# The mixers' products made from split weights, with GpSimd making the lower parts alone

## The chip, the cores and the metric

The kernel runs on one core of a Trainium2 chip. The metric is the device time of one execution, in microseconds (us). The engines are TensorE (PE in the profile, its weight loads PEld), VectorE (DVE), ScalarE (ACT), GpSimd (POOL) and SyncE (SP), which issues most transfers.

## The reference, cut to what matters

Two transformer blocks on 256 tokens of 2048 channels, in float32. The change is in the first block's mixers:

```python
h = rms_norm(x, mix_norm)
(u, q, f, i, og, cx, v, o, ig, fg, gates) = split(h @ w_in)
y_a = s5_mixer(u, ...)               # a linear recurrence per channel
y_b = hgrn2_mixer(q, f, i, og, ...)  # gated linear attention, 6 heads
y_c = mlstm_mixer(cx, v, o, ig, fg)  # 4 heads
merged = (sigmoid(g_a) * (y_a @ wb[:r_a]) + sigmoid(g_b) * (y_b @ wb[r_a:r_b])
          + sigmoid(g_c) * (y_c @ wb[r_b:]))
x = x + merged @ w_out
```

Then follow a convolved feed-forward layer and the second block (pooling, attention, experts, a gated embedding), which the change leaves alone.

## The kernel before, in words

Activations lie channels by tokens, in 16 tiles of 128x256. Weights come as a stream of panels, 1 MB each (128x2048), through `ring`, which has two slots; SyncE fills a slot in two halves. A panel is 16 blocks of 128x128 and gives one 128x256 output tile in one of four PSUM banks.

There are two ways to use a panel. In `project` (L510) TensorE multiplies the panel as it lies in the ring, in float32; the trace shows two passes of 256 columns per block, 32 per panel. In the split way (`project_split`, `products`, L521 to L523) the weights are first split into a rounded upper part and the rest. Per quarter of a panel, ScalarE copies the upper part to `whi` (`high_parts`, L399), then a subtraction writes the lower part to `wlo` (`rests`, L407): GpSimd takes quarters 0 and 2, VectorE 1 and 3. TensorE then makes three products per block: `whi` by `xhi`, `whi` by `xlo`, `wlo` by `xhi`, 48 per panel. A quarter of these is called a rest below, when it is the subtraction. `whi` and `wlo` hold one panel, so ScalarE refills a quarter once TensorE has used it. Semaphores: `w_hi` counts upper parts, `w_lo_pool` and `w_lo_dve` lower ones, `quarter_used` and `panel_done` TensorE's progress. The activations are split likewise (`x_high`, `x_rest`, L431 and L437).

Before the change the split way serves everything from `wout` on. The mixers use `project`. Each engine runs its own queue, in an order written out by hand:

- Panels `u` (4), then S5 in four groups. In a group TensorE runs `s5_inputs(g)`, six panels (`q`, `f`, `i`, `og`) and `s5_outputs(g)`. VectorE makes the angles (scalars, `reduce_angle`), waits for ScalarE's sines, forms cosines, rotates the inputs out of PSUM, scans (L1146) and rotates back; then `s5_outputs`, whose result is `s5_pre`.
- Two `cx` panels, S5's `glu`, five panels during which hgrn2's gates, scans (L1177) and first decays are made.
- hgrn2's six heads: scores (L697), three panels, output. VectorE masks the scores, then makes the next head's `decays`; ScalarE's exponential; `hg_eq` on VectorE (L1024, 128x2048) and `hg_ek` on GpSimd (L2003).
- Three panels, hgrn2's norm, four panels, then mLSTM: a convolution on VectorE, `qk` products, and four heads with three gate panels each. Then three panels, a norm, four panels.
- `merge`: for each of 16 output tiles one panel for the third gate (L510) and one of branch products (L823).

Of the kernel before, what the change touches and what calls it, by code (L numbers as in the profile page):

```python
# [29 lines left out]
P = 128  # L30
# [23 lines left out]
GATES_1 = 13  # L54
GATES_HEAD = 3
# [5 lines left out]
for _name, _k in (("u", 4), ("s5", 1), ("q", 6), ("f", 6), ("i", 6), ("og", 6), ("cx", 2), ("glu", 1), ("cx2", 4),  # L61
                  ("v", 6), ("o", 6), ("if", 1), ("ga", GATES_1), ("qk", 2), ("ga2", 16 - GATES_1), ("gb", 16), ("merge", 32),
                  ("wout", 16), ("up", 2 * FT), ("down", FT), ("in2", 17), ("pool", 1), ("uq", 2),
                  ("uqr", 1), ("ukn", 2), ("ukv", 2), ("wout2", 16), ("pq", 16), ("subk", 1),
                  ("eu", NK), ("ev", NK), ("pp", 2), ("pg", 16)):
    PANELS[_name] = _n
    _n += _k
# [17 lines left out]
ML_FIRST, ML_HEADS, ML_PER_HEAD, ML_ALL = 2, 7, 3, 19 + GATES_1  # L85
# [7 lines left out]
SPLIT = ("wout", "up", "down", "in2", "wout2", "pq", "eu", "ev", "pg")  # L93
# [16 lines left out]


XQ = {name: 4 * k for k, name in enumerate(("merged", "ffn", "mix2", "y", "ffn2", "ple"))}
# [28 lines left out]
ARENA1 = 35472  # L141
# [50 lines left out]
def two_blocks_kernel(nc, xT, stream, params, consts, mixc, pT, pos, outT):  # L192
    ctx = ExitStack()
    with ctx:
# [15 lines left out]
        with nc.sbuf_tensor("hn1", [P, D * 2], F32) as hn1, nc.sbuf_tensor("spare1", [P, 4096], F32), \  # L210
                nc.sbuf_tensor("arena1", [P, ARENA1], F32) as arena1:
            pass
        with nc.sbuf_tensor("below_mixcon", [P, 8192 + 95 * T], F32), nc.sbuf_tensor("mixcon", [P, NMIX], F32) as mixcon:
            pass
# [5 lines left out]
        with nc.sbuf_tensor("arena3", [P, ARENA2 + KD * T], F32) as arena3:  # L220
            pass
        arena2 = sb("arena2", [P, ARENA2])
# [10 lines left out]
        def area(at, n, parts=P):  # L233
            assert at + n <= ARENA1, (at, n)
            return arena1[0:parts, at:at + n]

# [8 lines left out]

        def nx(n=KD):
# [3 lines left out]
        Y0, W0 = 79 * T, 95 * T  # L250
        W1 = W0 + NMIX
# [9 lines left out]
        z2, y2 = area2(0, 17 * T), area2(W1 - 4096, KD * T)  # L261
# [22 lines left out]
        s5re, s5im, s5sin, s5cos, s5tmp = s5w  # L284

# [17 lines left out]
        merged = area(24 * T, KD * T)  # L303
# [11 lines left out]
        W2 = W1 - 4096 + KD * T  # L315
# [36 lines left out]
        x_hi = sem("x_hi")  # L352
        x_lo_pool, x_lo_dve = sem("x_lo_pool"), sem("x_lo_dve")
# [8 lines left out]
        dve_step, act_step, pool_step = sem("dve_step"), sem("act_step"), sem("pool_step")  # L362
# [64 lines left out]

        def x_high(act, name, q, src, i=None):

            c = slice(4 * q * T, 4 * (q + 1) * T) if i is None else bass.ds(i * (4 * T), 4 * T)  # L430
            act.activation(xhi[:, c], src[:, c], ACT.Copy).then_inc(x_hi, 1)  # L431

        def x_rest(eng, name, src, q):

            c = slice(4 * q * T, 4 * (q + 1) * T)
            eng.wait_ge(x_hi, XQ[name] + q + 1)
            eng.tensor_tensor(xlo[:, c], src[:, c], xhi[:, c].bitcast(F32), ALU.subtract) \  # L437
# [51 lines left out]
        def _(pe):  # L489
# [9 lines left out]
            def project(n, p, src, i=None, pern=0, perp=0, norm=None):  # L499

                arrive(n, i, pern)
                if i is not None:
                    pe.wait_ge(evac_done, i * perp + (p - 3))
                elif p >= 4:
                    pe.wait_ge(evac_done, p - 3)
                for k in range(KD):
                    if norm is not None and k % 4 == 0:

                        pe.wait_ge(rms_out, 4 * norm + k // 4 + 1)
                    mm = pe.matmul(ps[:, p % 4, 0:T], slot(n, k), src[:, k * T:(k + 1) * T],  # L510
                                   start=(k == 0), stop=(k == KD - 1))
                mm.then_inc(panel_done, 1)

# [11 lines left out]
            def project_split(n, p, name, i=None):  # L525


                pe.wait_ge(evac_done, turn(i, 4, p - 3))
                for g in range(4):
                    quarter_ready(n, g, i, 4)  # L530
                    if name:
                        pe.wait_ge((x_lo_pool, x_lo_dve)[g % 2], XQ[name] // 2 + g // 2 + 1)
                    for k in range(4 * g, 4 * g + 4):
                        t = slice(k * T, (k + 1) * T)
                        mm = products(ps[:, p % 4, 0:T], k, xhi[:, t], xlo[:, t], k == 0, k == KD - 1)
# [14 lines left out]
            def project_loop(n, p, count, src, first=None):  # L550

                done = 4 if p == 0 else 0
                turns = (count - done) // 4
                for j in range(done):
                    project(n + j, p + j, src, norm=first if j == 0 else None)
                if turns > 1:
                    with pe.Fori(0, turns) as i:
                        for j in range(done, done + 4):
                            project(n + j, p + j, src, i, 4, 4)
                    done += 4 * turns  # L560
                for j in range(done, count):
                    project(n + j, p + j, src)
# [15 lines left out]
            def split_residual(n, p, name, r):  # L578

                for j in range(6):  # L580
                    project_split(n + j, p + j, name if j == 0 else None)
                square_quarter(r, nx(), KD, 0)
                with pe.Fori(0, 2) as i:
                    for j in range(6, 10):
                        project_split(n + j, p + j, None, i)
# [1656 lines left out]
```

## Time and profile before

| what | us |
|---|---|
| median of 3 runs (3989.02 to 3997.87) | 3997.83 |
| the profiled execution | 4000.5 |
| its span, first to last instruction | 3998.9 |
| mean granted TensorE clock | 0.963 |

Busy time is the time in which an engine ran something. An instruction's duration includes waiting inside the engine, so the same instruction can show different lengths. Idle time in brackets stands ahead of an instruction, with what ended it.

### The profile page before, as it was taken

How to read it: one execution, taken by the hardware profiler on the slowest of the kernel's cores; microseconds unless marked ns; L12 is line 12 of the kernel's file. 1: busy time of each engine (PE TensorE's matmuls, PEld its weight loads, DVE VectorE, ACT ScalarE, POOL GpSimd, SP SyncE). 2: the span in 40 equal slices, each digit the busy share in tenths (PEclk: the TensorE clock that was granted, in tenths of full speed). 3: DMA queues.
4: the chain of work that ended last, by engine and by line, in shares of the span. 5: the costliest groups of instructions: out<-in, count | busy, mean ns of one | idle time of the engine just before them, and what ended most of it. 6: DMA issues, size and time to landing. Idle time of an engine off the chain costs nothing. (4 is left out here: it accounts for less than half of the span.)

```text
span 3998.9 us, 68815 instructions
## 1 busy us (share of the span) xinstructions
PE 3801.5 (95%) x23400; PEld 3430.3 (86%) x23400; DVE 1796.3 (45%) x3042; ACT 1631.9 (41%) x2697; POOL 1516.2 (38%) x1077
## 2 busy tenths in 40 slices
PE   7999999999899999997978899899999999999989
PEld 6888868889899999887846899899999888888879
DVE  4644232112466665334444339844444433333344
ACT  1121121103455555554323445455444455555544
POOL 0001000002455544443301344377777555555534
PEclk9999989999899999998976899899999999999999
DMA  4443333445466665553412454477788766666645
GB/s 159 139 146 109 124 104 117 157 147 168 149 222 232 229 201 174 192 192 103 134 63 74 153 169 165 137 181 183 182 182 182 217 220 213 219 215 219 218 141 168
DMA packets 216781, 669.88 MB, mean 168 GB/s; under 512 B 56865, under 2 KB 56993, under 8 KB 214129
## 3 DMA queue, kind: packets, MB, share of 16 engines
q1 hardware_dynamic: 172512, 630.40, 48.2%
q0 software_dynamic: 44176, 38.23, 5.6%
q8 instruction: 61, 1.00, 0.1%
q14 instruction: 32, 0.25, 0.0%
HBM read 647.43 MB, written 21.10 MB: 167 GB/s over the span
## 5 line engine op out<-in xcount | busy, mean ns | idle before, releaser
L399 ACT ACTIVATE whi<-ring 128x512 fp32r<-128x512 f32 x1876 | 1177.6, 633 | 1265.4 <-PE ps L523 806.2
L407 POOL TENSOR_TENSOR wlo<-ring,whi 128x512 fp32r<-128x512 f32 x746 | 1011.1, 1356 | 1274.2 <-ACT whi L399 1272.7
L521 PE MATMUL ps<-xhi,whi 128*128 128x256 f32 x4752 | 1361.7, 287 | 73.7 <-POOL xlo L437 25.0
L522 PE MATMUL ps<-xlo,whi 128*128 128x256 f32 x4752 | 1356.9, 286 | 0.0
L523 PE MATMUL ps<-xhi,wlo 128*128 128x256 f32 x4752 | 1356.8, 286 | 0.0
L407 DVE TENSOR_TENSOR wlo<-ring,whi 128x512 fp32r<-128x512 f32 x746 | 562.1, 757 | 1073.4 <-ACT whi L399 1069.3
L521 PEld LDWEIGHTS ps<-xhi,whi 128*128 128x128 f32 x4752 | 925.1, 195 | 78.7 <-issue 49.9
L522 PEld LDWEIGHTS ps<-xlo,whi 128*128 128x128 f32 x4752 | 925.1, 195 | 0.2
L523 PEld LDWEIGHTS ps<-xhi,wlo 128*128 128x128 f32 x4752 | 924.7, 195 | 0.0
L510 PE MATMUL ps<-hn,ring 128*128 128x256 f32 x3040 | 672.2, 383 | 6.0 <-DVE hn L1030 6.0
L510 PEld LDWEIGHTS ps<-hn,ring 128*128 128x128 f32 x3040 | 582.7, 192 | 89.4 <-issue 9.2
L602 PE MATMUL ps<-whi,xhi 128*128 128x512 f32 x1376 | 537.0, 390 | 7.8 <-DVE xlo L1024 4.9
L603 PE MATMUL ps<-wlo,xhi 128*128 128x512 f32 x1376 | 536.7, 390 | 0.0
L604 PE MATMUL ps<-whi,xlo 128*128 128x512 f32 x1376 | 536.5, 390 | 0.0
L2043 POOL DMA_INDIRECT gates<-arena x256 | 414.7, 1620 | 122.5 <-issue 97.1
L1648 ACT ACTIVATE arena<-ps 128x256 f32 (+4 forms) x340 | 132.6, 390 | 659.3 <-PE ps L510 568.5
L415 DVE TENSOR_TENSOR wlo<-ring,whi 128x512 fp32r<-128x512 f32 x384 | 264.6, 692 | 288.4 <-ACT whi L399 288.4
L602 PEld LDWEIGHTS ps<-whi,xhi 128*128 128x128 f32 x1376 | 259.1, 188 | 62.2 <-issue 8.1
L604 PEld LDWEIGHTS ps<-whi,xlo 128*128 128x128 f32 x1376 | 259.1, 188 | 54.1
L603 PEld LDWEIGHTS ps<-wlo,xhi 128*128 128x128 f32 x1376 | 259.2, 188 | 53.7
L437 POOL TENSOR_TENSOR xlo<-arena,xhi 128x1024 fp32r<-128x1024 f32 x12 | 28.4, 2364 | 655.6 <-ACT xhi L431 655.6
L1024 DVE TENSOR_TENSOR arena<-arena 128x256 f32 (+8 forms) x374 | 230.7, 631 | 57.0 <-ACT arena L1648 41.7
(184 smaller groups left out, 2000.9 us busy)
## 6 DMA issues: line engine op xcount, KB each, us to landing
ring<-stream SPq DMA_DIRECT2D x1190, 512.0 KB, 4.6
gates<-arena POOLq DMA_DIRECT2D x16, 1024.0 KB, 6.0
arena<-gates POOLq DMA_DIRECT2D x32, 512.0 KB, 6.2
gates<-arena POOLq DMA_INDIRECT x256
res<-xT SPq DMA_DIRECT2D x1, 2048.0 KB, 10.3
outT<-res POOLq DMA_DIRECT2D x1, 2048.0 KB, 7.8
parked<-outT POOLq DMA_DIRECT2D x1, 2048.0 KB, 9.5
outT<-res SPq DMA_DIRECT2D x4, 512.0 KB, 5.7
```

Source lines behind the costliest of these rows:

```text
L399: act.activation(quarters(whi, g), quarters(ring[:, n % SLOTS, :], g), ACT.Copy).then_inc(w_hi, 1)
L407: eng.tensor_tensor(quarters(wlo, g), quarters(ring[:, n % SLOTS, :], g), quarters(whi, g).bitcast(F32), ALU.subtract).then_inc(done, 1)
L415: dve.tensor_tensor(quarters(wlo, g), quarters(ring[:, n % SLOTS, :], g), quarters(whi, g).bitcast(F32), ALU.subtract).then_inc((w_lo_pool ...
L510: mm = pe.matmul(ps[:, p % 4, 0:T], slot(n, k), src[:, k * T:(k + 1) * T], start=(k == 0), stop=(k == KD - 1))
L521: pe.matmul(out, whi[:, b], hi, start=start, stop=False, **kw)
L522: pe.matmul(out, whi[:, b], lo, start=False, stop=False, **kw)
L523: return pe.matmul(out, wlo[:, b], hi, start=False, stop=stop, **kw)
L602: pe.matmul(ps[:, 4 * b + g, :], hi, whi[:, w], start=first, stop=False)
L603: pe.matmul(ps[:, 4 * b + g, :], hi, wlo[:, w], start=False, stop=False)
L604: mm = pe.matmul(ps[:, 4 * b + g, :], lo, whi[:, w], start=False, stop=end)
L1024: return dve.tensor_tensor(out, a, b, op)
L2043: pool.indirect_dma_start(gates, bass.IndirectOffsetOnAxis(ap=place[:, c:c + 1], axis=0), weight[:, c:c + 1], None, compute_op=ALU.add).th ...
```

## The change

All panels of the mixers that used `project` take the split way, and so do the branch products: 95 + 16 = 111 panels. In the mixers GpSimd makes all four rests of a panel (`rests_all`, `rests_alone`); in `merge`, from its third panel on, VectorE and GpSimd share them as elsewhere. ScalarE makes all upper parts (`read_ahead` issues those of the next split panel ahead of each copy out of PSUM). The normalised input and the branch outputs are split too (`x_high`, `x_rest` for `hn`; `yhi`, `ylo`). `hg_ek` moves from GpSimd to VectorE. The next group's angles move ahead of the wait for `s5_y`, and the sines ahead of a group's last panel. All 16 `ga` panels now lie before `qk`: hgrn2's heads take four panels each, one is left after hgrn2's norm; mLSTM's heads take two. The input `x` is loaded again by GpSimd during `merge`, because its place is used meanwhile. The memory of the mixers is laid out anew for the extra tiles.

The core of the diff:

```diff
-GATES_1 = 13
-GATES_HEAD = 3
+GATES_1 = 16
+GATES_HEAD = 2
...
-ML_FIRST, ML_HEADS, ML_PER_HEAD, ML_ALL = 2, 7, 3, 19 + GATES_1
+ML_FIRST, ML_HEADS, ML_PER_HEAD, ML_ALL = 2, 7, 4, 19 + GATES_1
...
-SPLIT = ("wout", "up", "down", "in2", "wout2", "pq", "eu", "ev", "pg")
+SPLIT = ("u", "q", "f", "i", "og", "cx", "cx2", "v", "o", "if", "ga", "gb", "merge", "wout", "up", "down", "in2", "wout2", "pq", "eu", "ev", "pg")
...
+def split_after(n):
+
+    return min(m for m in range(n + 1, NPANELS) if is_split(m))
...
-        def rests_both(dve, n, i=None, per=0):
+        def rests_all(eng, n, i=None, per=0):
 
 
             for g in range(4):
-                dve.wait_ge(w_hi, turn(i, 4 * per, 4 * split_index(n) + g + 1))
-                dve.tensor_tensor(quarters(wlo, g), quarters(ring[:, n % SLOTS, :], g), quarters(whi, g).bitcast(F32),
+                eng.wait_ge(w_hi, turn(i, 4 * per, 4 * split_index(n) + g + 1))
+                eng.tensor_tensor(quarters(wlo, g), quarters(ring[:, n % SLOTS, :], g), quarters(whi, g).bitcast(F32),
                                   ALU.subtract).then_inc((w_lo_pool, w_lo_dve)[g % 2], 1)
...
+            def project_loop(n, p, count, name=None):
+
+                for j in range(count):
+                    project_split(n + j, p + j, name if j == 0 else None)
...
-                project(n, OUT["gc"] + m, hn1, i, 8, 4)
-                arrive(n + 1, i, 8)
+                project_split(n, OUT["gc"] + m, None, i, 8, 4)
                 if m == 0:
-                    pe.wait_ge(S["yc_done"], 1)
+                    pe.wait_ge(y_lo, 3)
                 if m >= 2:
 
                     pe.wait_ge(S["branch_read"], m - 1 if i is None else i * 4 + (m - 1))
-                for k in range(KD):
-                    part = 0 if k < 4 else 1 if k < 10 else 2
-                    mm = pe.matmul(ps[:, 4 + 2 * (m % 2) + part // 2, (part % 2) * T:(part % 2 + 1) * T], slot(n + 1, k),
-                                   yt(k), start=k in (0, 4, 10), stop=k in (3, 9, 15), skip_group_check=True)
-                mm.then_inc(panel_done, 1)
+                for g in range(4):
+                    quarter_ready(n + 1, g, i, 8)
+                    for k in range(4 * g, 4 * g + 4):
+                        part = 0 if k < 4 else 1 if k < 10 else 2
+                        mm = products(ps[:, 4 + 2 * (m % 2) + part // 2, (part % 2) * T:(part % 2 + 1) * T], k, yhi(k), ylo(k),
+                                      k in (0, 4, 10), k in (3, 9, 15), skip_group_check=True)
+                    mm.then_inc(quarter_used if g < 3 else panel_done, 1)
...
             normalise(0, res, hn1, "mix", KD)
+            for q in (1, 3):
+                x_rest(dve, "hn", hn1, q)
...
+            def angles(g):
+
+                for j in range(4):
+                    L(ts(s5ang[:, j * T:(j + 1) * T], mc("tidx", T), s[2][:, 4 * g + j:4 * g + j + 1], None, ALU.mult))
+                tell("s5_angle", reduce_angle(s5ang, s5turn))
+
+            dve.wait_ge(x_lo_pool, XQ["hn"] // 2 + 2)
+            angles(0)
             for g in range(4):
...
+                if g < 3:
+                    angles(g + 1)
...
+                tell("hg_ek", tt(hd.rearrange("p (l t) -> p l t", t=T), hd.rearrange("p (l t) -> p l t", t=T),
+                                 hk[:, h * T:(h + 1) * T].unsqueeze(1).to_broadcast([P, 8, T]), ALU.mult))
...
+            for c, (k, n) in enumerate(Y_PARTS):
+                dve.wait_ge(y_hi, c + 1)
+                dve.tensor_tensor(ylo(k, n), yt(k, n), yhi(k, n).bitcast(F32), ALU.subtract).then_inc(y_lo, 1)
...
+            def gather(m, i=None):
+
+                rests(dve, PANELS["merge"] + 2 * m + 2, i, 8)
+                merge(m, i)
+                rests(dve, PANELS["merge"] + 2 * m + 3, i, 8)
+
             for m in range(4):
...
+            def read_ahead(n, p, count):
+
+
+                for j in range(count):
+                    if split_after(n + j) <= n + j + 2:
+                        high_parts(act, split_after(n + j))
+                    act.wait_ge(panel_done, n + j + 1)
+                    evac.link(fn(z[:, (p + j) * T:(p + j + 1) * T], ps[:, (p + j) % 4, 0:T], ACT.Copy))
+
+            def read_mixers(j, count):
+                read_ahead(ml_panel(j), ZC + j, count)
...
+            high_parts(act, PANELS["u"])
             root(0)
+            for q in range(4):
+                act.wait_ge(rms_out, q + 1)
+                x_high(act, "hn", q, hn1)
...
+            def sines(g):
+                act.wait_ge(S["s5_angle"], g + 1)
+                step.link(fn(s5tmp, s5ang, ACT.Sin, scale=0.5))
+                tell("s5_sin", fn(s5sin, s5ang, ACT.Sin))
+
+            read_ahead(PANELS["u"], 0, 3)
+            sines(0)
+            read_ahead(PANELS["u"] + 3, 3, 1)
             for g in range(4):
-                act.wait_ge(S["s5_angle"], g + 1)
-                step.link(fn(s5tmp, s5re, ACT.Sin, scale=0.5))
-                tell("s5_sin", fn(s5sin, s5re, ACT.Sin))
-                read_outputs(PANELS["q"] + 6 * g, ZQ + 6 * g, 6, z, ZQ + 6 * g)
+                n, p = PANELS["q"] + 6 * g, ZQ + 6 * g
+                read_ahead(n, p, 5)
+                if g < 3:
+                    sines(g + 1)
+                read_ahead(n + 5, p + 5, 1)
                 act.wait_ge(S["s5_pre"], g + 1)
-                tell("s5_gelu", fn(yt(g), s5tmp[:, 0:T], ACT.Gelu_apprx_tanh))
-            read_outputs(ml_panel(0), ZC, ML_FIRST, z, ZC)
...
+            read_mixers(ML_FIRST, 1)
...
+            read_mixers(ML_FIRST + 1, ML_HEADS - ML_FIRST - 3)
 
             def decay(h):
                 act.wait_ge(S["hg_exp"], h + 1)
                 tell("hg_decay", fn(hd, hd, ACT.Exp))
 
             decay(0)
-            read_outputs(ml_panel(ML_HEADS - 2), ZC + ML_HEADS - 2, 2, z, ZC + ML_HEADS - 2)
+            read_mixers(ML_HEADS - 2, 2)
...
+                read_mixers(j, 2)
                 if h + 1 < HG:
                     decay(h + 1)
-                j = ML_HEADS + ML_PER_HEAD * h
-                read_outputs(ml_panel(j), ZC + j, ML_PER_HEAD, z, ZC + j)
...
+            gates(GATES_HEAD * MH + 3, 1)
+            for k in range(2):
+                step.link(fn(zt(ZGA + 8 * k, 8), zt(ZGA + 8 * k, 8), ACT.Sigmoid))
+            gates(GATES_HEAD * MH + 4, 16 - GATES_HEAD * MH - 4)
+            for k in range(2):
+                ins = fn(zt(ZGB + 8 * k, 8), zt(ZGB + 8 * k, 8), ACT.Sigmoid)
+                step.link(ins) if k == 0 else tell("sig_ab", ins)
+            act.wait_ge(S["yc_done"], 1)
+            for k, n in Y_PARTS:
+                fn(yhi(k, n), yt(k, n), ACT.Copy).then_inc(y_hi, 1)
...
+                high_parts(act, PANELS["merge"] + 2 * m + 1, i, 8)
+                act.wait_ge(panel_done, turn(i, 8, PANELS["merge"] + 2 * m + 1))
...
                 evac.link(fn(mg[3 + m % 2], ps[:, (OUT["gc"] + m) % 4, 0:T], ACT.Sigmoid))
+                high_parts(act, PANELS["merge"] + 2 * m + 2, i, 8)
...
-            ek = Count(pool, S["hg_ek"])
-            for h in range(HG):
-                pool.wait_ge(S["hg_eq"], h + 1)
-                ek.link(pool.tensor_tensor(hd.rearrange("p (l t) -> p l t", t=T), hd.rearrange("p (l t) -> p l t", t=T),
-                                           hk[:, h * T:(h + 1) * T].unsqueeze(1).to_broadcast([P, 8, T]), ALU.mult))
...
+            def rests_alone(n, count):
+
+                turns = count // 4 if count >= 8 else 0
+                if turns:
+                    with pool.Fori(0, turns) as i:
+                        for j in range(4):
+                            rests_all(pool, n + j, i, 4)
+                for j in range(4 * turns, count):
+                    rests_all(pool, n + j)
+
+            rests_all(pool, PANELS["u"])
+            for q in (0, 2):
+                x_rest(pool, "hn", hn1, q)
+            rests_alone(PANELS["u"] + 1, 3)
+            rests_alone(PANELS["q"], PANELS["glu"] - PANELS["q"])
+            rests_alone(PANELS["cx2"], PANELS["qk"] - PANELS["cx2"])
+            rests_alone(PANELS["gb"], 18)
+            rests_loop(pool, PANELS["merge"] + 2, 16)
+            pool.wait_ge(S["yc_done"], 1)
+            pool.dma_start(res[:], xT).then_inc(x_back, 16)
+            rests_loop(pool, PANELS["merge"] + 18, 14)
             for q in (0, 2):
```

## Rows read from the trace of the kernel before

**Rows 1.** The page: each engine's busy time with its share and instructions.
```profile
PE 3801.5 (95%) x23400; PEld 3430.3 (86%) x23400; DVE 1796.3 (45%) x3042; ACT 1631.9 (41%) x2697; POOL 1516.2 (38%) x1077
```

**Rows 2.** Windows: stretch, length, busy us (instructions) by engine, granted clock, DMA share, GB/s.
```profile
65.30:243.60 178.30, 175.88 (x884) 151.18 (x881) 116.66 (x127) 26.61 (x41) 0.00 (x0) 0.99 0.42 141
300.10:467.80 167.70, 155.00 (x826) 137.93 (x827) 71.27 (x135) 18.36 (x28) 22.56 (x5) 1.00 0.34 113
467.80:525.70 57.90, 51.13 (x238) 44.68 (x237) 28.80 (x37) 8.56 (x11) 0.00 (x0) 0.97 0.43 146
560.70:691.00 130.30, 130.30 (x581) 109.12 (x581) 20.31 (x37) 11.23 (x26) 0.00 (x0) 0.96 0.35 117
691.00:725.70 34.70, 34.70 (x162) 30.54 (x162) 13.39 (x11) 12.91 (x12) 0.00 (x0) 1.00 0.41 138
725.70:940.00 214.30, 214.30 (x995) 188.41 (x994) 31.83 (x75) 12.97 (x24) 6.62 (x4) 1.00 0.45 152
1100.00:1500.00 400.00, 400.00 (x3336) 400.00 (x3335) 244.63 (x384) 229.54 (x349) 202.77 (x155) 1.00 0.67 221
```

**Rows 3.** Timeline, GpSimd and VectorE where both work: start, us, instruction, [idle <-releaser].
```profile
2434.28 1.30 POOL L407 TENSOR_TENSOR wlo<-ring,whi 128x512 fp32r<-128x512 f32 x1 [2.76 <-ACT whi L399]
2434.43 3.30 DVE L1024 TENSOR_TENSOR arena<-arena 128x2048 f32<-128x2048 f32 x1
2436.01 2.85 POOL L407 TENSOR_TENSOR wlo<-ring,whi 128x512 fp32r<-128x512 f32 x1 [0.43 <-ACT whi L399]
...
2148.58 2.34 POOL L437 TENSOR_TENSOR xlo<-arena,xhi 128x1024 fp32r<-128x1024 f32 x1 [57.48 <-ACT xhi L431]
2149.82 1.57 DVE L1027 TENSOR_SCALAR arena<-arena 128x128 f32<-128x128 f32 x2
```

**Rows 4.** Groups by line in 1100:1500, VectorE reading PSUM: busy us, mean ns.
```profile
L1030 DVE SCALAR_TENSOR_TENSOR arena<-ps,par,arena 128x254 f32<-128x254 f32 x70 | 33.7, 481 | 10.2
```

**Rows 5.** Timeline, one of S5's four groups on VectorE, and TensorE beside it.
```profile
72.94 1.23 DVE L1030 SCALAR_TENSOR_TENSOR arena<-arena 128x1024 f32<-128x1024 f32 x1 [2.34 <-ACT arena L1648]
...
110.36 1.52 DVE L1027 TENSOR_SCALAR arena<-mixcon,arena 128x256 f32<-128x256 f32 x4
...
121.46 1.23 DVE L1030 SCALAR_TENSOR_TENSOR arena<-arena 128x1024 f32<-128x1024 f32 x1 [3.62 <-ACT arena L1648]
...
123.45 2.48 DVE L1024 TENSOR_TENSOR arena<-ps,arena 128x1024 f32<-128x1024 f32 x2
...
131.00 5.77 DVE L1146 TENSOR_TENSOR_SCAN arena<-arena 128x256 f32<-128x256 f32 x8
136.81 7.52 DVE L1024 TENSOR_TENSOR arena<-arena 128x1024 f32<-128x1024 f32 x6
...
111.58 41.71 PE L510 MATMUL ps<-hn,ring 128*128 128x256 f32 x192
```

**Rows 6.** Timeline, S5's glu products, hgrn2's scans and first scores.
```profile
257.42 7.07 PE L668 MATMUL ps<-arena,ring 128*128 128x256 f32 x32
...
278.18 7.76 DVE L1177 TENSOR_TENSOR_SCAN arena<-con,arena 128x64 f32<-128x64 f32 x24 [2.46 <-ACT arena L1648]
...
300.07 3.81 PE L697 MATMUL ps<-arena 128*128 128x128 f32 x32 [0.83 <-POOL arena L2003]
```

**Rows 7.** Timeline, decays of hgrn2's second head, VectorE and ScalarE.
```profile
308.90 2.51 DVE L1024 TENSOR_TENSOR arena<-arena 128x128 f32<-128x128 f32 x12
...
312.73 1.91 ACT L1648 ACTIVATE arena<-arena 128x2048 f32<-128x2048 f32 x1 [12.81 <-DVE arena L1027]
...
314.74 2.29 DVE L1024 TENSOR_TENSOR arena<-arena 128x2048 f32<-128x2048 f32 x1 [2.11 <-ACT arena L1648]
```

**Rows 8.** Timeline, mLSTM heads and what follows them: TensorE and ScalarE.
```profile
588.20 20.89 PE L510 MATMUL ps<-hn,ring 128*128 128x256 f32 x96
...
671.33 1.48 ACT L1648 ACTIVATE arena<-arena 128x1536 f32<-128x1536 f32 x1 [6.06 <-DVE arena L1024]
...
719.33 7.74 ACT L1648 ACTIVATE arena<-arena 128x2048 f32<-128x2048 f32 x4
```

More of the change, by code:

```diff
@@ L221, in two_blocks_kernel, with within @@
             pass
+        def within(name, at, n, dt):
+            with nc.sbuf_tensor("below_" + name, [P, at], F32), nc.sbuf_tensor(name, [P, n], dt) as a:
+                pass
+            return a
+        Y0 = 79 * T + NMIX
+        W1 = Y0 + KD * T
+        mixcon = within("mixcon", 79 * T, NMIX, F32)
+        with nc.sbuf_tensor("mhl", [P, 2 * KD * T], F32R) as mhl:
+            mhi, mlo = (mhl[:, k * KD * T:(k + 1) * KD * T] for k in range(2))
+        yhi_most, yhi_last = within("yhi_most", 32 * T, 15 * T, F32R), within("yhi_last", W1 + 6 * T, T, F32R)
+        ylo_all = within("ylo_all", Y0, KD * T, F32R)
         arena2 = sb("arena2", [P, ARENA2])
@@ L301, in two_blocks_kernel, with yhi, ylo @@
         mden = area(W1 + 5640, T)
-        merged = area(24 * T, KD * T)
+        merged = zt(ZGA, KD)
+        Y_PARTS = ((0, 8), (8, 7), (15, 1))
+        def yhi(k, n=1):
+            return yhi_most[:, k * T:(k + n) * T] if k < 15 else yhi_last[:]
+        def ylo(k, n=1):
+            return ylo_all[:, k * T:(k + n) * T]
+        hn1 = zt(ZGB, KD)
         mg = [area(W1 + k * T, T) for k in range(6)]
@@ L628, in _ @@
             sum_squares(0, hn1, KD)
-            project_loop(PANELS["u"], 0, 4, hn1, first=0)
+            project_loop(PANELS["u"], 0, 4, "hn")
             pe.wait_ge(S["s5_bcopied"], 1)
@@ L793, in gates @@
             def gates(j, count):
-                project_loop(PANELS["ga2"] + j, ZGA + GATES_1 + j, count, hn1)
+                project_loop(PANELS["gb"] + j, ZGB + j, count)
             for h in range(MH):
@@ L1126, in quad @@
                 return a.rearrange("p (t c) -> p t c", c=T)
+            def angles(g):
[4 more added lines that the diff above has]
+            angles(0)
             for g in range(4):
-                for j in range(4):
-                    L(ts(s5re[:, j * T:(j + 1) * T], mc("tidx", T), s[2][:, 4 * g + j:4 * g + j + 1], None, ALU.mult))
-                tell("s5_angle", reduce_angle(s5re, s5im))
                 dve.wait_ge(S["s5_sin"], g + 1)
@@ L1152, in _ @@
                 tell("s5_state", tt(s5im, s5im, s5tmp, ALU.add))
+                if g < 3:
+                    angles(g + 1)
                 dve.wait_ge(S["s5_y"], g + 1)
-                tell("s5_pre", stt(s5tmp[:, 0:T], zt(ZU + g), pc("s5_d", g), ps[:, 4, 0:T], ALU.mult, ALU.add))
+                if g:
+                    dve.wait_ge(S["s5_gelu"], g)
+                tell("s5_pre", stt(s5pre, zt(ZU + g), pc("s5_d", g), ps[:, 4, 0:T], ALU.mult, ALU.add))
             dve.wait_ge(S["s5_sig"], 4)
@@ L1310, in _ @@
                 for m in range(4, 8):
-                    merge(m, i)
+                    gather(m, i)
                 for c in cs:
-                    c.leave(3)
+                    c.leave(2)
+            for m in range(12, KD - 1):
+                gather(m)
+            merge(KD - 1)
             x_rest(dve, "merged", merged, 1)
@@ L1827, in _ @@
             tell("ml_og", fn(zt(ZO, 6), zt(ZO, 6), ACT.Sigmoid))
-            gates(GATES_HEAD * MH + 3, 32 - GATES_1 - GATES_HEAD * MH - 3)
-            for k in range(4):
-                ins = fn(zt(ZGA + 8 * k, 8), zt(ZGA + 8 * k, 8), ACT.Sigmoid)
-                step.link(ins) if k < 3 else tell("sig_ab", ins)
+            gates(GATES_HEAD * MH + 3, 1)
[8 more added lines that the diff above has]
+                fn(yhi(k, n), yt(k, n), ACT.Copy).then_inc(y_hi, 1)
             def gate(m, i=None):
-                act.wait_ge(panel_done, PANELS["merge"] + 2 * m + 1 if i is None else i * 8 + (PANELS["merge"] + 2 * m + 1))
+                high_parts(act, PANELS["merge"] + 2 * m + 1, i, 8)
+                act.wait_ge(panel_done, turn(i, 8, PANELS["merge"] + 2 * m + 1))
                 if m >= 2:
@@ L2119, in _layout @@
     at += 8
[L2120 to L2121 removed]
+    put("ga", _columns(w[:, at:at + D]))
     put("gb", _columns(w[:, at + D:at + 2 * D]))
```

112 lines of the change are left out of this document (43 added, 69 removed).

## The prediction

> **What bounds the kernel now.** I read the page first. TensorE is busy for 95% of the span [rows 1], so its work is the budget and the other engines count only where they make it wait. An average over stages hides where that is, so the windows come next [rows 2]. In `merge` and in mLSTM's heads TensorE is busy the whole time. S5 leaves it about 2 us idle in 178, and hgrn2's heads 13 in 168. So it sets the pace nearly everywhere before the change, and a cheaper panel seems to be worth its full difference.
>
> *The cheaper panel.* The 192 instructions of six float32 panels take 41.71 us [rows 5], which is 6.95 a panel; `merge` agrees with 214.3/31 = 6.91 [rows 2]. In the stretch of split panels 3336 instructions, 48 to a panel, take 400 us: 5.76 a panel, 1.44 a quarter. The granted clock is 1.00 there, the 2.4 GHz level, as in most of the mixers [rows 2], so the clock gives no difference. 111 panels by 1.19 are 132 us of possible gain.
>
> *What stands against it.* The timeline shows what a rest does to VectorE [rows 3]. A rest alone takes GpSimd 1.30 us. The 128x2048 product that overlaps one takes VectorE 3.30 us, and the same shape alone 2.29 [rows 7]; the next rest, queued behind that product, takes 2.85. A TENSOR_SCALAR of two at 0.29 each becomes 1.57 beside a GpSimd subtraction. So an operation of VectorE on data in SBUF and a rest shut each other out, and a meeting costs VectorE about 1.0 us. An operation with one operand in PSUM is not held: 70 of them average 0.48 us beside the rests of that stretch [rows 4]. Before the change GpSimd is idle in the mixers but for `hg_ek` (0 in S5, 22.56 us in hgrn2's heads [rows 2]). After it, it makes a rest for every quarter, one each 1.44 us at TensorE's pace. Four rests take 5.2 us undisturbed, just under the panel's 5.76; disturbed, they don't fit.
>
> The Trainium skill ("SBUF — State Buffer", Who interferes with whom) says that a VectorE instruction with two SBUF inputs contends with a GpSimd instruction that reads SBUF. The trace agrees for the products above. It would put the scans of S5 and hgrn2, which have two such inputs, among the operations that are held, as the sum below does; without that the sum is that of rival one.
>
> **The change part by part**, in the order of time, against the profiled execution's own 4000.5 us.
>
> *Entry.* Four `u` panels become 1.19 cheaper each, but S5's first inputs wait for the transfer and the preparation of its own panel anyway, so that gain is not counted. Splitting `hn` adds subtractions of 2.34 us on GpSimd [rows 3], one or two of them ahead of the first products: 0 to 4.7. I take +3.
>
> *S5's four groups.* One takes 178.3/4 = 44.6 us now. TensorE's share after: 44.6 − 41.7 = 2.9 around the panels, at most 6.8 with waits on VectorE, and 6 x 5.76 = 34.6, so 37.5 to 41.4. VectorE's own chain through a group [rows 5]: from the angles (110.36) to the end of the last rotation (136.81 + 7.52 = 144.33) it is 34.0, 3.6 of that waiting for the sines, and an operation out of PSUM, `s5_pre`, ahead of it, 0.5 as in [rows 4]: 34.5. Moving the angles ahead of `s5_y` takes them out of the wait for TensorE, but the next group's state still needs them, the sines and the 22.9 us behind them, in this order on one engine. Before, this fits into 44.6. Now 24 rests fall into it. They are free during the sines (3.6) and the four products out of PSUM (5.0), which covers about four; some 20 are met, at 1.0 each. The group becomes 34.5 + 20 = 54. From the first group's cosines (72.94) to the window's end (243.6) were 170.7; after, three groups of 54 and a last one from its cosines to its output, 22.9 + 20 + 4 = 47, make 209: +38. Bounds: TensorE's pace (4 x 41.3 − 7 = 158, −13), and every rest met, +48. Two `cx` panels: −2.
>
> *hgrn2's preparation* (35.6 us, from the end of the glu products, 257.42 + 7.07 = 264.5, to the scores at 300.07 [rows 6]). VectorE's chain sets it, not the five panels. Up to the logarithm about four rests are met (+4), in the scans and first decays (7.76 + 3.8) about eight (+8); then the fifth panel's upper parts stand behind the exponential on ScalarE's queue (+3). Sum +15; bounds +3 (the last alone) and +18.
>
> *hgrn2's heads.* 167.7/6 = 28.0 us each, of which three panels are 20.9 and the rest of TensorE's work 7.1. With four split panels TensorE needs 23.0 + 7.1 = 30.1. The chain after: scores and values 4.5, two panels to 16. Beside them the mask, then the decays: 2.51 for twelve products [rows 7] and 1.2 of small steps, all SBUF to SBUF. In 3.75 us of such short work nearly every 0.4 us meets a rest, so I take 12.3 in place of 3.75, and the exponential (1.91) ends near 20.4. Then `hg_eq` and `hg_ek` (now also on VectorE, 2.29 each) hold GpSimd while the fourth panel's rests are due: 20.4 + 0.6 for an upper part + 4 x 1.30 + 2 x 2.29 = 30.8, last quarter's products 1.44, output 2.6: about 35. Five heads by 6.9 and a little of the sixth: +36. Bounds: +13 (TensorE's pace) and +45 (each of the 16 rests costs 1.0 beyond the 1.44, less the waits that already hold them).
>
> *467.8 to 525.7.* Norm, reciprocal and convolution on VectorE set this; TensorE has one panel where it had four. −1.5, from −4 to +3.
>
> *mLSTM's heads and three panels* (130.3 us, TensorE always busy). VectorE is busy for 20 us in 130, so rests meet little. Two panels a head instead of three cheapened: 20.89 [rows 8] becomes 11.5, −9.4 four times; three later panels −3.6; ScalarE's square, which already waits 6.06 us for VectorE [rows 8], now shows, +2.3. Sum −39; bounds −41 and −32.
>
> *691.0 to 725.7.* Six panels stand here now, 34.6 us, which is the old length; ScalarE's root and sigmoids (1.48 and the like, 7.74 for the last four [rows 8]) now stand in a queue that also makes upper parts, so upper parts come late, and `yhi` and `ylo` follow the last: +10, from +5 to +14.
>
> *`merge`.* 31 panels by 1.15: −36. The rests are shared here, as in the stretch that shows 5.76. The reload of `x`, 2 MB on GpSimd's queue with 15 panels still to go, hides, but its issue delays rests: +2. Bounds −38 and −30.
>
> Sum: +3 + 38 − 2 + 15 + 36 − 1.5 − 39 + 10 − 34 = +25.5, so 4026. The profiled execution lies 2.7 above the median of 3997.83, so the forecast is 4023.
>
> **The rivals.**
> 1. *Scans are not held, and meetings are fewer.* No scan overlaps GpSimd's work before, so no row excludes it. S5 loses four meetings a group and some pauses (−5 x 4), hgrn2 four more: −24, about 3999.
> 2. *The other side: the rests find their gaps.* GpSimd runs ahead into VectorE's pauses, and arbitration favours the short operations, so that TensorE sets S5 and the heads. For it: VectorE is busy only 117 of 178 us in S5 [rows 2]. Against it: the chain there is serial, so its pauses are those at its ends. All low bounds, with some stalls: 0 − 13 − 2 + 3 + 13 − 4 − 39 + 8 − 36 = −70, about 3928. It decides if a group stays below 42 us and a head below 31.
> 3. *GpSimd becomes the pace.* If a met rest takes it 2.3 us (between 1.30 and 2.85 [rows 3]), a panel takes 9.2, an S5 group 6 x 9.2 + 6.8 = 62 and a head 36.8 + 7.1 = 44: +32 and +45 over the forecast, of which half seems a fair reading, since not all are met: about 4062.
>
> **How the numbers follow.** The meeting of rests and VectorE is shown; how many happen is the guess. Forecast 0.45, rival one 0.18, rival two 0.28, rival three 0.09. A difference under 0.3% (12 us) is about what a measurement of this kernel cannot tell from none. The forecast's own range is 4000 to 4045, so a part of it, 0.05, and most of rival one are "same": faster 0.31, same 0.19, slower 0.50. Both signs are likely, so the range of 8 in 10 reaches from 3932, into rival two, to 4060.
>
> **What would show it.** S5's group period near 54 against 41; scans longer than 0.72 us each if held; the rest's mean in the mixers well above 1.30; TensorE's share in S5 down to about 75%; a head near 35; mLSTM's heads near 17 and `merge` at 5.76 a panel. If the first and fifth fail, the forecast is wrong by the sign.

## The result, and the profile of the changed kernel

The changed kernel takes 4028.28 us (median of five runs, 4016.74 to 4037.9) against 3997.83 before: 1.008 of it, 95% interval 1.0057 to 1.0104. It is slower by 30 us, with the forecast at 4023.

The profiled execution took 4035.5 us. The table gives each stage between two TensorE instructions: S5 from the start of its first inputs to the end of its last outputs, the heads from the start of the first scores to the end of the last output, and so on.

| stage | before | after | difference | forecast |
|---|---|---|---|---|
| up to S5's first inputs | 63.2 | 62.2 | −1.0 | +3 |
| S5's groups | 180.3 | 212.0 | +31.7 | +38 |
| `cx`, glu products | 20.9 | 18.6 | −2.3 | −2 |
| hgrn2's preparation | 35.6 | 53.0 | +17.4 | +15 |
| hgrn2's heads | 167.9 | 216.1 | +48.2 | +36 |
| up to mLSTM's scores | 87.9 | 89.3 | +1.4 | −1.5 |
| mLSTM's heads, three panels | 131.8 | 92.2 | −39.6 | −39 |
| last gate panels, `merge` | 252.4 | 230.9 | −21.5 | −24 |
| everything later | | | +0.6 | 0 |

Panels also changed their stage: hgrn2's heads hold 24 instead of 18, the stretch up to mLSTM's scores four instead of seven, mLSTM's heads with the three panels 11 instead of 15, and five gate panels stand ahead of `merge` instead of four. So +48.2 and −39.6 are not costs and gains of the split way alone.

The windows of the changed kernel, for the same stages (length, busy us of TensorE, its weight loads, VectorE, ScalarE and GpSimd, granted clock, DMA share, GB/s), answer to [rows 2]; the first line is S5 before the change, in the limits of the table:

```profile
63.20:243.60 180.40, 177.95 (x897) 152.59 (x897) 118.62 (x131) 26.61 (x41) 0.00 (x0) 0.98 0.43 142
...
62.20:274.30 212.10, 166.21 (x1281) 153.89 (x1282) 190.53 (x131) 84.86 (x141) 170.91 (x99) 0.90 0.39 124
345.90:562.00 216.10, 182.75 (x1404) 178.23 (x1405) 128.34 (x140) 76.81 (x130) 141.62 (x96) 0.93 0.37 117
651.30:743.50 92.20, 90.05 (x625) 81.23 (x626) 21.19 (x40) 39.08 (x71) 58.28 (x47) 0.94 0.41 135
743.50:974.40 230.90, 219.70 (x1794) 217.31 (x1792) 107.91 (x149) 116.88 (x183) 117.11 (x88) 0.99 0.53 177
```

TensorE is busy for 166 of 212 us in S5, where it had been busy for 178 of 180. VectorE's busy time there went from 119 to 191 us, though its work in S5 is the same. In mLSTM's heads and in `merge` TensorE is still busy nearly throughout (90 of 92 and 220 of 231 us), and there the cheaper panels show. Its mean granted clock fell from 0.98 to 0.90 in S5 and from 1.00 [rows 2] to 0.93 in hgrn2's heads.

The timeline of one S5 group (start, us, instruction, idle ahead of it) answers to [rows 5]. First VectorE:

```profile
132.24 1.22 DVE L1029 TENSOR_TENSOR arena<-ps,arena 128x1024 f32<-128x1024 f32 x1
133.50 2.20 DVE L1029 TENSOR_TENSOR arena<-arena 128x1024 f32<-128x1024 f32 x1
135.73 13.15 DVE L1158 TENSOR_TENSOR_SCAN arena<-arena 128x256 f32<-128x256 f32 x8
148.92 13.25 DVE L1029 TENSOR_TENSOR arena<-arena 128x1024 f32<-128x1024 f32 x6
```

then GpSimd, and ScalarE at the start of the group:

```profile
133.32 31.28 POOL L436 TENSOR_TENSOR wlo<-ring,whi 128x512 fp32r<-128x512 f32 x17
...
121.08 2.15 ACT L1682 ACTIVATE arena<-arena 128x1024 f32<-128x1024 f32 x2 [10.95 <-DVE arena L1032]
123.26 2.19 ACT L420 ACTIVATE whi<-ring 128x512 fp32r<-128x512 f32 x4
```

The eight scans take 13.15 us where they took 5.77, the six products 13.25 instead of 7.52. GpSimd runs 17 rests without a gap in 31.28, 1.84 each. The two alternate: an operation of VectorE, a rest, and so on. ScalarE's sines wait 10.95 us for the angles, and the next group's first upper parts stand behind them.

hgrn2's second half of a head shows the other pattern (VectorE, ScalarE, GpSimd, TensorE), which answers to [rows 7]:

```profile
428.45 10.58 DVE L1029 TENSOR_TENSOR arena<-arena 128x128 f32<-128x128 f32 x12
...
442.36 5.56 DVE L1029 TENSOR_TENSOR arena<-arena 128x2048 f32<-128x2048 f32 x2 [2.11 <-ACT arena L1682]
...
440.35 1.91 ACT L1682 ACTIVATE arena<-arena 128x2048 f32<-128x2048 f32 x1 [2.56 <-DVE arena L1032]
442.29 2.19 ACT L420 ACTIVATE whi<-ring 128x512 fp32r<-128x512 f32 x4
...
443.00 9.74 POOL L436 TENSOR_TENSOR wlo<-ring,whi 128x512 fp32r<-128x512 f32 x5 [4.12 <-ACT whi L420]
...
445.92 0.35 PE L532 MATMUL ps<-xhi,whi 128*128 128x256 f32 x1 [3.32 <-POOL wlo L436]
449.11 0.58 PE L532 MATMUL ps<-xhi,whi 128*128 128x256 f32 x1 [0.96 <-POOL wlo L436]
```

Twelve small products that took 2.51 take 10.58. ScalarE stands idle for 2.56 us on the exponential's operand while the first quarters of `whi` are free again, and makes four upper parts back to back only after the exponential. The rests that follow meet `hg_eq` and `hg_ek`, and TensorE waits.

### The profile page after: what moved, and what is told of

Read it like the earlier page. It is cut to its first block and busy times, and to the rows that moved or that the text cites. A ratio compares the mean times of both kernels' runs of the same rounds, so it can differ in the third digit from the quotient of the medians.

```text
span 4033.8 us, 74230 instructions
## 1 busy us (share of the span) xinstructions
PE 3712.3 (92%) x25176; PEld 3421.5 (85%) x25176; DVE 2019.0 (50%) x3113; ACT 1901.2 (47%) x3146; POOL 2056.1 (51%) x1458
## 5 line engine op out<-in xcount | busy, mean ns | idle before, releaser
L420 ACT ACTIVATE whi<-ring 128x512 fp32r<-128x512 f32 x2320 | 1452.6, 633 | 1649.8 <-PE ps L534 1152.8
L532 PE MATMUL ps<-xhi,whi 128*128 128x256 f32 x6016 | 1738.7, 289 | 160.9 <-POOL wlo L436 57.4
L428 POOL TENSOR_TENSOR wlo<-ring,whi 128x512 fp32r<-128x512 f32 x806 | 1090.0, 1353 | 1360.8 <-ACT whi L420 1360.7
L533 PE MATMUL ps<-xlo,whi 128*128 128x256 f32 x6016 | 1725.2, 287 | 0.0
L534 PE MATMUL ps<-xhi,wlo 128*128 128x256 f32 x6016 | 1724.1, 287 | 0.0
L532 PEld LDWEIGHTS ps<-xhi,whi 128*128 128x128 f32 x6016 | 1173.1, 195 | 180.4 <-issue 111.4
L533 PEld LDWEIGHTS ps<-xlo,whi 128*128 128x128 f32 x6016 | 1174.4, 195 | 0.2
L534 PEld LDWEIGHTS ps<-xhi,wlo 128*128 128x128 f32 x6016 | 1173.2, 195 | 0.0
L436 POOL TENSOR_TENSOR wlo<-ring,whi 128x512 fp32r<-128x512 f32 x324 | 484.5, 1520 | 298.3 <-ACT whi L420 294.1
L1029 DVE TENSOR_TENSOR arena<-arena 128x256 f32 (+8 forms) x380 | 334.5, 894 | 53.6 <-ACT arena L1682 39.4
L1682 ACT ACTIVATE arena<-arena 128x256 f32<-128x256 f32 (+7 forms) x122 | 88.6, 727 | 147.3 <-DVE arena L1032 89.6
```

Of the source, the lines that this page charges most:

```text
L420: act.activation(quarters(whi, g), quarters(ring[:, n % SLOTS, :], g), ACT.Copy).then_inc(w_hi, 1)
L428: eng.tensor_tensor(quarters(wlo, g), quarters(ring[:, n % SLOTS, :], g), quarters(whi, g).bitcast(F32), ALU.subtract).then_inc(done, 1)
L436: eng.tensor_tensor(quarters(wlo, g), quarters(ring[:, n % SLOTS, :], g), quarters(whi, g).bitcast(F32), ALU.subtract).then_inc((w_lo_pool ...
L532: pe.matmul(out, whi[:, b], hi, start=start, stop=False, **kw)
L533: pe.matmul(out, whi[:, b], lo, start=False, stop=False, **kw)
L534: return pe.matmul(out, wlo[:, b], hi, start=False, stop=stop, **kw)
```

## The experiments

Two accounts of the loss were put against each other: the meetings of rests and VectorE (the forecast's), and the place of upper parts on ScalarE's queue, behind sines and exponentials that wait for VectorE. Both can hold, each in its own stage or together in one. Times of one run stand without an interval, and two executions of the same work differ by up to 12 us in one stretch (see the stretch up to mLSTM's scores below); so the argument goes by stage lengths, which come from the trace of each run.

**thin.** The rests nearly without length; most of each lower part keeps old values.

```diff
-                            rests_all(pool, n + j, i, 4)
+                            make(n + j, i, 4)
...
+                    pool.tensor_tensor(quarters(wlo, g)[:, 0:16], quarters(ring[:, n % SLOTS, :], g)[:, 0:16], quarters(whi, g)[:, 0:16].bitcast(F32), ALU.subtract).then_inc((w_lo_pool, w_lo_dve)[g % 2], 1)
```

> GpSimd's rests of the mixers' panels (after the first u panel, up to the last ga panel) cover 16 of their 512 columns; the other columns of the lower parts are left as they were. Order, queues and waits stay. If the meetings of rests and VectorE cost the time: S5's group falls from 52.2 to 38-42 us, hgrn2's preparation (glu to the first scores) from 53 to about 38, a head from 37.6 to about 31, in all some 100 us less, about 3925. If ScalarE's order (upper parts queued behind sines and exponentials) costs it: those pauses of TensorE stay and the whole is 4000 or more.

Measured: 3948.39 us. S5's group 37.7, preparation 43.9, a head 31.2. S5 has become shorter than before the change (160.9 against 180.3), at the pace of TensorE:

```profile
62.00:222.90 160.90, 149.85 (x1281) 145.66 (x1282) 117.79 (x128) 85.21 (x141) 39.98 (x100) 0.97 0.51 167
```

So 80 us of the median (87 of the profiled 4035.5) hang on the rests. The preparation falls less than expected: 9 us. TensorE waits there 4.75 us ahead of the fifth panel, until ScalarE has made the exponential, four upper parts and a copy, so ScalarE's order holds part of it.

**zero.** GpSimd fills instead of subtracting.

```diff
+pool.memset(quarters(wlo, g).bitcast(F32), 0.0)
```

> The same panels, but GpSimd writes zeros over each whole 128x512 quarter of the lower parts instead of the subtraction; so it reads nothing from SBUF and the lower parts' products add nothing. If any work of GpSimd on SBUF shuts VectorE out, VectorE's scans and products in S5 stay longer than alone (scan above 0.72, product of 1024 above 1.23 us) by as much as the filling takes. If only GpSimd's reading does, they have their own lengths again and the stages are those of the thin run, 3925 or so, unless the filling takes longer than 1.44 us a quarter. The Trainium skill (SBUF - State Buffer, Who interferes with whom) states the second.

Measured: 3926.31 us; group 37.7, preparation 39.9, head 30.5. Of the 22 us below thin, 12 lie in the stretch up to mLSTM's scores (77.5 against 89.3), where nothing was changed. The timeline of its S5, VectorE and GpSimd:

```profile
84.33 1.42 DVE L1158 TENSOR_TENSOR_SCAN arena<-arena 128x256 f32<-128x256 f32 x2
85.78 7.52 DVE L1029 TENSOR_TENSOR arena<-arena 128x1024 f32<-128x1024 f32 x6
93.34 1.74 DVE L1032 TENSOR_SCALAR arena<-mixcon,arena 128x256 f32<-128x256 f32 x4
95.11 1.75 DVE L1032 TENSOR_SCALAR arena<-arena 128x1024 f32<-128x1024 f32 x2
...
87.17 0.53 POOL L2070 MEMSET wlo<- 128x512 f32 x1 [0.99 <-ACT whi L420]
88.53 0.53 POOL L2070 MEMSET wlo<- 128x512 f32 x1 [0.83 <-ACT whi L420]
```

Fills of 0.53 us lie wholly within the six products, which take 7.52 us, to the hundredth what they take alone [rows 5]. So a fill, which only writes, doesn't hold a product or a scan (0.69 us for all 32 of S5's scans, as before the change). The TENSOR_SCALARs are held a little: 1.74 for four that take 1.52 alone, 1.75 for two that take 1.42. The Trainium skill ("SBUF — State Buffer", Who interferes with whom) says both: a product of two SBUF inputs contends with GpSimd's reads only, and copies and tensor_scalars can take the shared pair of ports whole. The trace agrees.

**halves.** Each rest as two subtractions of 256 columns.

> GpSimd makes each of its rests as two subtractions of 256 columns. If a meeting costs VectorE the rest of the subtraction under way, each met operation is held about 0.5 us instead of 1.0, a scan takes about 1.2 instead of 1.61; but GpSimd, let in once per operation of VectorE, gets half a rest each time, so TensorE waits longer for lower parts: S5's group between 46 and 56. If a meeting has a fixed price, the scans stay at 1.6 and S5's group grows to 60 and more.

Measured: 4027.76 us; groups 50.6, 51.6 and 47.4, heads unchanged at 37.7; S5 as a whole 212.8, since its first outputs come 8 us later. Its groups by form in a stretch of S5 (busy us, mean ns):

```profile
L441 POOL TENSOR_TENSOR wlo<-ring,whi 128x256 fp32r<-128x256 f32 x16 | 18.7, 1166 | 0.0
L1163 DVE TENSOR_TENSOR_SCAN arena<-arena 128x256 f32<-128x256 f32 x8 | 8.4, 1052 | 0.3
L1034 DVE TENSOR_TENSOR arena<-arena 128x1024 f32<-128x1024 f32 x8 | 12.6, 1573 | 0.3
```

A scan is held 0.36 us instead of 0.92, a product 0.35 instead of 0.95. A subtraction alone takes 1.29 us in the changed kernel's trace and one of 256 columns 0.74 here, so the hold is 0.34 to 0.39 us less than the subtraction in both. The price of a meeting follows the length of the subtraction, as it does if an operation waits for what is left of it, and is not a fixed sum. The whole gains nothing clear: GpSimd is let in once per operation and now gets half a rest for it.

**late_exp.** ScalarE's exponential behind the third panel's copy.

```diff
-                read_mixers(j, 2)
+                read_mixers(j, 3)
                 if h + 1 < HG:
                     decay(h + 1)
-                read_mixers(j + 2, ML_PER_HEAD - 2)
+                read_mixers(j + 3, ML_PER_HEAD - 3)
```

> In hgrn2's heads ScalarE makes the next head's exponential after the third panel's copy instead of the second's, so the fourth panel's upper parts no longer stand behind it. If this order costs time there: TensorE's pause of 3.3 us and the next of 1.0 ahead of the fourth panel go, hg_eq and hg_ek end some 6 us sooner against the panels, and a head falls from 37.6 to 32-34: 20 to 30 us less, about 4003. If only the meetings set the head, it stays at 37 and the time at 4028 within 5.

Measured: 4010.18 us (4003.48 to 4017.84), 1.0031 of the kernel before (1.0020 to 1.0041). A head takes 32.3 to 33.8 and the heads together 195.2. Four panels of a head run in 23.28 us, TensorE's own pace; what waits now is the scores, 2.53 us:

```profile
437.16 1.91 ACT L1682 ACTIVATE arena<-arena 128x2048 f32<-128x2048 f32 x1
439.10 1.16 ACT L420 ACTIVATE whi<-ring 128x512 fp32r<-128x512 f32 x2
...
445.36 5.44 PE L701 MATMUL ps<-arena 128*128 128x128 f32 x32 [2.53 <-DVE arena L1237]
```

One step moved in ScalarE's order is worth 21 of the 48 us by which the heads grew, with all rests and all meetings kept. That doesn't make the order the larger of two separate costs: in thin, with the order as it is and the meetings all but gone, the heads take 185.8, which is 30 less. The meetings make the exponential late, and the order lets this reach TensorE; either remedy alone removes most of the loss. Some 13 of the 48 come of the six more panels even at TensorE's pace, the low bound of the prediction; zero's heads, at 181.8, are near it.

**late_sines.** The same move in S5: the sines behind the sixth panel's copy.

> In S5 ScalarE makes the next group's sines after the sixth panel's copy, so the next group's first upper parts are made ahead of the sines. If ScalarE's order costs time there: the first panel starts 2.8 us sooner after the inputs and a group shortens by 2 to 4, 10 us in all. If VectorE's own chain with its meetings sets the group: no less than 52, since the sines come no sooner, perhaps 1 us more because rests start earlier and are met more.

Measured: 4038.07 us; groups 52.4 to 53.6, S5 213.8. So this place in ScalarE's order costs nothing in S5: the group is VectorE's chain.

**ek_pool.** `hg_ek` back on GpSimd, behind the rests of a head's third panel.

> hg_ek goes back to GpSimd, placed behind the rests of a head's third panel; the rest as in the changed kernel. If the heads wait for VectorE, taking 3.2 us off it saves up to 3 a head, 4010. If GpSimd's product, 4.5 us in the kernel before, only keeps the fourth panel's rests waiting as long as VectorE's did, a head stays at 37 to 39 and the time at 4028 within 10.

Measured: 4058.63 us; a head takes 41.0, the preparation 57.3. Both expectations were too low. GpSimd (first two rows) and TensorE:

```profile
459.33 4.49 POOL L2087 TENSOR_TENSOR arena<-arena 128x2048 f32<-128x2048 f32 x1 [5.85 <-DVE arena L1029]
463.90 4.98 POOL L436 TENSOR_TENSOR wlo<-ring,whi 128x512 fp32r<-128x512 f32 x4
...
465.31 0.55 PE L532 MATMUL ps<-xhi,whi 128*128 128x256 f32 x1 [8.11 <-POOL wlo L436]
```

GpSimd waits 5.85 us for `hg_eq` with the fourth panel's rests queued behind, then multiplies for 4.49; TensorE waits 8.11. Against this place in GpSimd's queue, `hg_ek` on VectorE is worth 3.4 us a head.

**s5_float.** Only `u` and S5's 24 panels in float32.

> Only u and S5's 24 panels are projected in float32; hgrn2's, mLSTM's and merge's stay split. If each stage's loss is its own: S5 falls from 212 to about 181 and hgrn2's preparation and heads stay at 53 and 216: about 32 less, 3997 to 4004. If the loss moves on (a late start paid back), hgrn2's stages grow and less than 15 is gained.

Measured: 4007.83 us, 20 less than the median of the changed kernel and 28 less than its profiled execution; S5 179.4, preparation 53.3, heads 216.2. So the losses of the stages are separate.

**late_split.** All panels up to `ga` in float32; `gb` and `merge` split.

```diff
-SPLIT = ("u", "q", "f", "i", "og", "cx", "cx2", "v", "o", "if", "ga", "gb", "merge", ...
+SPLIT = ("gb", "merge", ...
```

> u, q, f, i, og, cx, v, o, if and ga are projected in float32 as before the change; gb and merge stay split, and the new order of panels and steps stays. No rest is made before mLSTM's heads. If the meetings are the loss: S5 212 to about 181, preparation 53 to 36, heads 216 to 6 x 34.9 = 209 (four panels of 6.95 and 7.1), cx +2, so 53 less than 4028: about 3975. If the new order itself costs (angles, sines, hg_ek on VectorE, four panels a head), S5 and the preparation stay above 190 and 45 and the time above 4000.

Measured: 3977.22 us (3974.36 to 3979.24), 0.9964 (0.9953 to 0.9974). Windows of S5 and the heads:

```profile
64.10:243.40 179.30, 176.92 (x897) 151.77 (x897) 118.56 (x131) 25.73 (x41) 0.00 (x0) 0.99 0.43 143
300.10:509.60 209.50, 196.70 (x1020) 174.65 (x1020) 82.89 (x141) 20.69 (x34) 0.00 (x0) 1.00 0.37 121
```

The preparation takes 35.6. The new order of angles, sines and `hg_ek` costs nothing beside float32 panels. With four panels a head in either way, the split way makes the heads only 6.6 us longer (216.1 against 209.5), where at TensorE's pace 24 cheaper panels would have saved 29.

**late_split_order.** The same with the panels' order of before: 13 `ga` panels ahead of `qk`, three panels a head.

> As late_split, but with the panels' order of before: 13 ga panels ahead of qk, three panels a head, three ga and sixteen gb panels split around mLSTM's heads. From before: 19 gate panels by 1.19 and merge by 36 less, ScalarE's late upper parts after the heads 11 and the reload 2 more: 46 less than 3998, about 3952. If the gain of split panels there came only from moving ga panels forward, it stays within 20 of 3998.

Measured: 3957.58 us (3951.39 to 3958.65), 0.9914 (0.9895 to 0.9932), 6 above the expectation. It is 20 less than late_split, of which three more split panels explain about 4: the new places of the panels cost time of their own. Ahead of `qk` TensorE waits 6.8 us here, 27.5 in late_split and 28.7 in the changed kernel.

**order_early_y.** One more `ga` panel ahead of `qk`, and `yhi` ahead of the last gate panel; the edit stands against late_split_order.

```diff
-GATES_1 = 13
+GATES_1 = 14
...
-            gates(GATES_HEAD * MH + 4, 32 - GATES_1 - GATES_HEAD * MH - 4)
+            gates(GATES_HEAD * MH + 4, 32 - GATES_1 - GATES_HEAD * MH - 5)
+            act.wait_ge(S["yc_done"], 1)
+            for k, n in Y_PARTS:
+                fn(yhi(k, n), yt(k, n), ACT.Copy).then_inc(y_hi, 1)
+            gates(31 - GATES_1, 1)
```

> From late_split_order (3957.6): one more ga panel goes ahead of qk, where TensorE waits for VectorE anyway, and ScalarE copies the branches' upper parts ahead of the last gate panel. If TensorE's waits in these two places are what is left of the change's cost, the panel saves 5.8 and the wait of 6.8 ahead of merge falls below 2: 3946 to 3950. If the clock after the pause moves instead, the stretch before mLSTM's heads changes by up to 11 either way.

Measured: 3959.39 us (3958.03 to 3959.69), 0.9915: nothing gained on late_split_order, where 3946 to 3950 was expected. Fewer panels cover mLSTM's norm now, so ScalarE's wait for it leaves TensorE idle for 7.86 us in place of 6.81, and the stretch before mLSTM's scores grew by 3.4.

**order_16.** All 16 `ga` panels in float32 ahead of `qk`, three a head, two split panels in each of mLSTM's heads, `yhi` early.

> As order_early_y, but all 16 ga panels in float32 ahead of qk, three a head, so ten panels stand in the stretch where VectorE makes hgrn2's norm and mLSTM's convolution, and mLSTM's heads take two panels. Against order_early_y two float32 panels more (13.9) in a stretch that is then full, two split ones less (11.5): +2 if the clock is the same. If TensorE, busier there, comes to qk at a higher granted clock, qk's products take 17 in place of 29 and the time is 3936 to 3942.

Measured: 3948.76 us (3946.82 to 3956.45), 0.9896 of the kernel before (0.9874 to 0.9917), the lowest time here of a kernel that leaves no work out; its interval overlaps that of late_split_order. TensorE waits 3.3 us ahead of `qk` and takes 19.2 for its products (22.6 with the small products behind them), the first 6 at the lower level of the clock and the rest at 2.4 GHz; I had expected 17 and 3936 to 3942. The wait ahead of `merge` is 2.73. Windows of its S5, its heads, and the stretch around `qk`:

```profile
64.40:243.70 179.30, 176.91 (x897) 151.76 (x897) 118.54 (x131) 25.75 (x41) 0.00 (x0) 0.99 0.43 142
300.20:468.40 168.20, 155.22 (x827) 138.16 (x828) 82.69 (x140) 18.39 (x28) 0.00 (x0) 1.00 0.34 113
530.00:566.00 36.00, 31.58 (x125) 18.14 (x123) 3.66 (x9) 14.66 (x29) 0.00 (x0) 0.91 0.25 82
```

## Why the forecast held, step by step

The total is nearer than its parts. The stages of the profiled execution add to +34.9 where +25.5 was summed: the entry and S5 came out 10 below their terms, hgrn2's preparation and heads 15 above, and these errors cancel in part. That is luck.

*Entry* (+3, −1.0): the first products start 1.9 us later, as forecast, but from there to S5's first inputs it takes 2.9 less. The cheaper `u` panels, whose gain was not counted, give it back.

*S5* (+38 forecast, +31.7 measured): the step held. VectorE's chain became the group, 52.2 us where 54 was forecast. From the cosines to the end of the rotation it takes 37.9 to 38.8 instead of 22.9. Some 20 operations of a group are held, as counted, but at 0.9 us each instead of 1.0, and the sines' wait of 3.62 fell to between 1.8 and 3.1 us; VectorE has no other pause in these groups. (By the same sum the bound with every rest met is +56 and not +48; nothing hangs on it.) Scans are held (1.64 us each with their gaps against 0.72), so rival one is out. That the meetings cause it is shown by thin and zero, and late_sines speaks against ScalarE's order.

*hgrn2's preparation* (+15, +17.4): the sum held; its three items were 4, 8 and 3 and came out as 2.9, 7.8 and 6.7. The first is right by luck. Four operations are held there, as counted, but in thin and zero, where rests don't hold them, the scans still begin 2.5 us late: four upper parts and a copy stand between two activations on ScalarE's queue for 2.46 us. The second held: eight of the 24 scans are held, as counted, 16 not. The last item was too small: TensorE waits 10.07 us for the fifth panel, whose upper parts stand behind the exponential and whose rests then meet `hg_eq` and `hg_ek`, which I had charged in the heads but not here:

```profile
335.74 0.55 PE L532 MATMUL ps<-xhi,whi 128*128 128x256 f32 x1 [10.07 <-POOL wlo L436]
```

How much of this item is meetings stays open. It is 5.7 in thin and 1.8 in zero, which both take them away: after its wait of 4.75 us thin's TensorE makes the fifth panel in 8.5 us at a granted clock of 0.64, zero's, after 1.7, in 5.8 at 1.00. So the order on ScalarE and the clock after a pause have a part in it.

*hgrn2's heads* (+36, +48.2): the mechanism held; the term mis-sized is the end of the exponential. I put it at 20.4 us into a head; counted from the head's first TensorE instruction (L684) it comes at 23.9. The decays took 11.8 where 12.3 was taken, but ahead of them the mask's two products and two reductions end only 9.7 us into the head, some 4 later than I let them. In the kernel before they end at 9.6 (327.11 to 336.69), so this could have been read there. All later steps move by that, five times. What follows the exponential took 13.9 us where 14.6 was summed, with one term in it that was put at nothing, TensorE's clock. After the pauses the last three quarters of the fourth panel take 6.36 us at a granted clock of 0.65, where three quarters at 1.00 take 4.32; that is about 2 us a head, an estimate from these rows. late_exp, which has no pause there, makes its fourth panel at 1.00.

*mLSTM and `merge`* (−39 and −24; −39.6 and −21.5): held within 3 us, the gate panels and `merge` apart at +12.1 and −33.5 (+10 and −34). VectorE has little to do in mLSTM's heads (21 of 92 us), and in `merge` it shares the rests. Of the −39.6, 28 are four float32 panels that now stand elsewhere.

*The stretch up to mLSTM's scores* (−1.5, +1.4) hides something that the sum left out. TensorE stands idle for 28.7 us ahead of `qk`, and then makes its products at a granted clock of 0.50:

```profile
616.00:651.00 35.00, 33.47 (x78) 14.38 (x78) 3.66 (x9) 11.81 (x27) 0.00 (x0) 0.50 0.09 31
```

late_exp, whose work is the same in this stretch, took 77.4 us for it and the profiled changed kernel 89.3. After the same pause (28.68 us) the clock of late_exp rises to 2.4 GHz within the products (the second row), that of the changed kernel stays at 1.2 GHz through them:

```profile
584.00:606.00 22.00, 8.87 (x26) 3.51 (x26) 14.04 (x32) 7.68 (x10) 0.00 (x0) 0.58 0.00 1
606.00:612.00 6.00, 6.00 (x25) 3.00 (x24) 0.00 (x0) 2.29 (x6) 0.00 (x0) 1.00 0.00 0
```

That is 12 us between executions of the same work. The other runs with this pause show it too: the 64 products behind it take 30.1 us in thin, late_sines and s5_float as in the changed kernel, 25.8 in ek_pool, and 18.9 to 19.1 in zero, halves and late_exp. It may be why the changed kernel's runs spread over 21 us; this was not tried by itself, and why the clock rises in one execution and not in another stays open.

Rival two, the rests in VectorE's pauses, is out: it needed a group below 42 and a head below 31. Rival three is out as a pace of its own: GpSimd is busy 171 of 212 us in S5 and 142 of 216 in the heads, so it stands idle in both, while VectorE's chain in S5 has no pause but the sines. zero and thin can't decide this one, since they take away the meetings and GpSimd's own time together.

## What to carry to other kernels

Price work that is handed to an "idle" engine by what it shuts out on its neighbour, and in the stage where the neighbour's chain is serial: here rests cost nothing that shows in mLSTM's heads, and about 0.9 us for each one met in S5. When a queue makes something that another engine needs soon, put it ahead of any instruction that waits for a late chain; in the heads that alone was worth 21 us. Look too at what a pause of TensorE does to its clock in the trace, and at the places of the panels: moving gate panels forward left TensorE waiting 28.7 us ahead of `qk` instead of 6.8. And split a change by stages before judging it: the half that suits its stages is worth 1% of the kernel (order_16), the whole costs 0.8%.

## What the runs showed of the hardware beyond what was expected

A fill of 128x512 by GpSimd takes 0.53 us and leaves products and scans on VectorE at their own length, while TENSOR_SCALARs beside it grow from 0.71 to 0.88 us each (1.75 for two). A scan that meets GpSimd's subtractions is held the longer the longer they are: 0.92 us beside those of 512 columns, 0.36 beside those of 256. Products with an operand in PSUM keep their 1.22 us for 128x1024 beside the rests.
